# Attention of two half heads: one full-array product for the scores and one per key tile for the values

### What is the reference?

```python
# first block: chunks of 64 queries see their own chunk and the 8 before them
s = jnp.einsum('bhnqd,bhnkd->bhnqk', qc, kb).astype(jnp.float32) * (Dh ** -0.5) + bias[:, None]
s = jnp.where(valid[:, None, :], s, -jnp.inf)
p = jax.nn.softmax(s, axis=-1).astype(v.dtype)
o = jnp.einsum('bhnqk,bhnkd->bhnqd', p, vb)
...
# second block: a neighbourhood on a grid, 4 rows of 64 columns
s = jnp.einsum('bhrcd,bhrikd->bhrcik', qg.astype(jnp.float32),
               k_blk.astype(jnp.float32)) * scale + bias[None]
p = jax.nn.softmax(s.reshape(b, NA_HEADS, rows, GRID_W, kr * GRID_W), axis=-1)
p = p.reshape(b, NA_HEADS, rows, GRID_W, kr, GRID_W)
o = jnp.einsum('bhrcik,bhrikd->bhrcd', p, v_blk.astype(jnp.float32))
```

### What does the change do?

The two halves of the keys are written side by side into a buffer `keys` of 2 x 256 columns: columns of head 0 hold data in partitions 0 to 63 and zeros elsewhere, columns of head 1 the other way round. One product with the full 128-partition query tile gives the scores of both heads next to each other in `psS`. The buffer is `sqb`, which is set to zero ahead of each loop. The bias is added for both heads in one instruction. The probability transposes are ordered by key tile instead of by head, so that the transposed probabilities of both heads for one key tile lie side by side; one product per key tile with both heads' values (128 columns of weights) gives a 128 x 512 result, of which the two off-diagonal quarters are not used. The results are taken from the two other quarters, with one copy and one subtraction per head.

```diff
+        keys = sqb
+        both_heads = psS[:, :].rearrange("p (h t) -> p h t", h=2)
...
-                    for h, bank in enumerate((psS, psX)):
-                        q0 = 64 * h
-                        done = nc.tensor.matmul(bank[:, 0:nk], wk(6)[q0:q0 + 64, a * P:(a + 1) * P],
-                                                wk(7)[q0:q0 + 64, 0:nk], start=True, stop=True)
-                    done.then_inc(S(f"scores_full{x}"), 1)
+                    nc.tensor.matmul(psS[:, 0:2 * nk], wk(6)[:, a * P:(a + 1) * P], keys[:, :, 0:nk], start=True, stop=True)\
+                      .then_inc(S(f"scores_full{x}"), 1)
...
             def prob_transposes(x):
-                parts = [(0, 0), (0, 1), (1, 1)] if x == 1 else [(0, 0), (0, 1), (1, 0), (1, 1)]
                 def job(i):
 
                     pe.wait_ge(S(f"probs_ready{x}"), i * 2 + 2)
-                    for h, bank in enumerate((psT, psX)):
-                        for n, (k, q) in enumerate(parts):
+                    for k, bank in enumerate((psT, psX)):
+                        parts = [(h, q) for h in range(2) for q in range(k if x == 1 else 0, NT)]
+                        for n, (h, q) in enumerate(parts):
                             done = nc.tensor.transpose(bank[:, n * P:(n + 1) * P], probs[:, q, h, k * P:(k + 1) * P], ident[:, :])
                         done.then_inc(S(f"pT_full{x}"), 1)
...
-                    pe.wait_ge(S(f"pT_ready{x}"), i * 3 + 3)
+                    pe.wait_ge(S(f"pT_ready{x}"), i * 2 + 2)
                     av = head_value(1, i) if x == 1 else near_value(i)
-                    for h in range(2):
-                        nc.tensor.matmul(psS[64 * h:64 * h + 64, 0:T], av[:, 0, 64 * h:64 * h + 64],
-                                         pT[:, 0:2, :] if h == 0 else wk(6), start=True, stop=False, skip_group_check=True)
-                    for h in range(2):
-                        dst = psS[64 * h:64 * h + 64, :]
-                        if x == 1:
-                            done = nc.tensor.matmul(dst[:, P:T], av[:, 1, 64 * h:64 * h + 64],
-                                                    pT[:, 2, :] if h == 0 else wk(7)[:, 0:P],
-                                                    start=False, stop=True, skip_group_check=True)
-                        else:
-                            done = nc.tensor.matmul(dst[:, 0:T], av[:, 1, 64 * h:64 * h + 64],
-                                                    pT[:, 2:4, :] if h == 0 else wk(7),
-                                                    start=False, stop=True, skip_group_check=True)
+                    t0 = P if x == 1 else 0
+                    nc.tensor.matmul(psS[:, :], av[:, 0, :], pT[:, :, :], start=True, stop=False, skip_group_check=True)
+                    done = nc.tensor.matmul(both_heads[:, :, t0:T], av[:, 1, :], work[:, 6:8, 0:T - t0],
+                                            start=False, stop=True, skip_group_check=True)
                     done.then_inc(S(f"attended{x}"), 1)
...
             def high_of_attention(x, i, X):
                 act.wait_ge(S(f"attended{x}"), i + 1)
-                act.activation(X[:, ds(i + HEADS, 1), 0:T], psS[:, 0:T].rearrange("p (a t) -> p a t", a=1),
-                               ACT.Copy).then_inc(S(f"ybh_ready{x}"), 1)
+                for h in range(2):
+                    half = slice(64 * h, 64 * h + 64)
+                    act.activation(X[half, ds(i + HEADS, 1), 0:T], both_heads[half, h:h + 1, :], ACT.Copy)\
+                       .then_inc(S(f"ybh_ready{x}"), 1)
...
-                for h, bank in enumerate((psS, psX)):
-
-                    c1 = P * a + T - 1
-                    rel = bias[:, h, c1:(c1 - nk if c1 >= nk else None):-1]
-                    link(V.scalar_tensor_tensor(probs[:, a, h, 0:nk], bank[:, 0:nk], AT_SCALE, rel, ALU.mult, ALU.add))
+                c1 = P * a + T - 1
+                rel = bias[:, :, c1:(c1 - nk if c1 >= nk else None):-1]
+                link(V.scalar_tensor_tensor(probs[:, a, :, 0:nk], psS[:, 0:2 * nk].rearrange("p (h n) -> p h n", h=2), AT_SCALE, rel,
+                                            ALU.mult, ALU.add))
...
+            def key_halves(p, i, c, b, t, bank, s, value):
+
+                tile_sum(p, i, c, b, t, bank, wk(7))
+                link(V.tensor_tensor(keys[0:64, 0, :], wk(7)[0:64, :], rs[0:64, :], ALU.mult))
+                mark(V.tensor_tensor(keys[64:P, 1, :], wk(7)[64:P, :], rs[64:P, :], ALU.mult), s, value)
+
+            link(V.memset(keys[:, :, :], 0.0))
...
-                        scaled_tile(p, i, 3, b, 3, bank, wk(7), S("k_z"), i + 1)
+                        key_halves(p, i, 3, b, 3, bank, S("k_z"), i + 1)
...
+                if b == 7:
+                    dve.wait_ge(sq_added, 2 * KD)
+                    dve.wait_ge(sq2_added, KD)
+                    link(V.memset(keys[:, :, :], 0.0))
...
-                        scaled_tile(p, i, 1, b, 1, bank, wk(7), S("k_z2"), i + 1)
+                        key_halves(p, i, 1, b, 1, bank, S("k_z2"), i + 1)
```

More of the change, by code:

```diff
@@ L826, in softmax_exp, with evac_pT @@
                     ins.then_inc(S(f"exp_done{x}"), 1)
[L828 to L832, removed]
-                else:
-                    act.activation(wk(6), psX[:, 0:T], ACT.Copy).then_inc(S(f"pT_ready{x}"), 1)
-                    act.activation(wk(7)[:, 0:(n - 2) * P], psX[:, T:n * P], ACT.Copy).then_inc(S(f"pT_ready{x}"), 1)
+            def evac_pT(k, x, i):
+                act.wait_ge(S(f"pT_full{x}"), i * 2 + k + 1)
+                if k == 0:
+                    ins = act.activation(pT[:, :, :].rearrange("p a t -> p (a t)"), psT[:, :], ACT.Copy)
+                else:
+                    n = P if x == 1 else T
+                    ins = act.activation(work[:, 6:8, 0:n], psX[:, 0:2 * n].rearrange("p (h t) -> p h t", h=2), ACT.Copy)
+                ins.then_inc(S(f"pT_ready{x}"), 1)
             def high_of_attention(x, i, X):
                 act.wait_ge(S(f"attended{x}"), i + 1)
-                act.activation(X[:, ds(i + HEADS, 1), 0:T], psS[:, 0:T].rearrange("p (a t) -> p a t", a=1),
-                               ACT.Copy).then_inc(S(f"ybh_ready{x}"), 1)
+                for h in range(2):
+                    half = slice(64 * h, 64 * h + 64)
+                    act.activation(X[half, ds(i + HEADS, 1), 0:T], both_heads[half, h:h + 1, :], ACT.Copy)\
+                       .then_inc(S(f"ybh_ready{x}"), 1)
             for i in range(p.iters):
@@ L1276, in low_of_attention @@
             def low_of_attention(x, i, X):
-                dve.wait_ge(S(f"ybh_ready{x}"), i + 1)
-                mark(V.tensor_tensor(X[:, ds(i + HEADS, 1), T:2 * T], psS[:, 0:T].rearrange("p (a t) -> p a t", a=1),
-                                     X[:, ds(i + HEADS, 1), 0:T].bitcast(F32), ALU.subtract), S(f"yb_ready{x}"), i + 1)
+                for h in range(2):
+                    half = slice(64 * h, 64 * h + 64)
+                    dve.wait_ge(S(f"ybh_ready{x}"), i * 2 + h + 1)
+                    ins = V.tensor_tensor(X[half, ds(i + HEADS, 1), T:2 * T], both_heads[half, h:h + 1, :],
+                                          X[half, ds(i + HEADS, 1), 0:T].bitcast(F32), ALU.subtract)
+                    if h:
+                        mark(ins, S(f"yb_ready{x}"), i + 1)
+                    else:
+                        link(ins)
+            def key_halves(p, i, c, b, t, bank, s, value):
[3 more added lines that the diff above has]
+            link(V.memset(keys[:, :, :], 0.0))
             p = ph["vals1"]
```

### What does the profiler show before the change?

The page is one execution under the profiler, slowest core; times in us unless marked ns, Lnnn a source line. Parts: engine busy times, 40 slices in busy tenths (PEclk is TensorE's granted clock), DMA queues, the critical chain, the costliest instruction groups (busy, mean ns, idle before and its releaser), DMA issues.

```text
span 2827.2 us, 42014 instructions
## 1 busy us (share of the span) xinstructions
PE 2808.4 (99%) x15978; PEld 2422.0 (86%) x15978; DVE 2147.9 (76%) x3223; ACT 1518.7 (54%) x2250; POOL 127.6 (5%) x121
## 2 busy tenths in 40 slices
PE   9999999999999999999999999999999999999998
PEld 6888888888888888888888888888888888888887
DVE  5688788888677777777786676778778887777876
ACT  5556665566444444444465555556555555555554
POOL 0000000100100000000050000000000000000002
PEclk9999999999999999999999999999999999999999
DMA  7555454446565565555565655555556655555553
GB/s 266 183 162 168 157 175 157 162 164 192 174 201 192 183 192 193 184 191 191 185 215 194 192 170 183 185 175 185 188 184 187 196 189 190 188 189 189 188 191 121
DMA packets 157304, 521.21 MB, mean 184 GB/s; under 512 B 28976, under 2 KB 31408, under 8 KB 156976
## 3 DMA queue, kind: packets, MB, share of 16 engines
q1 hardware_dynamic: 155952, 516.26, 56.3%
q10 hardware_dynamic: 1152, 2.27, 0.2%
HBM read 516.37 MB, written 2.10 MB: 183 GB/s over the span
## 4 chain that ended last, share of the span: by engine, by line
PE 99%; ACT 0%; DVE 0%; DMA 0%; issue 0%; ACTq 0%; SPq 0%; DVEq 0%
PE acc L380 40%; PE acc L385 20%; PE psT L380 9%; PE psX L380 9%; PE psT L385 4%; PE psX L385 4%; PE acc_first L380 1%; PE psA L513 1%; PE acc L413 1%; PE acc L415 1%; PE acc L414 1%; PE psS L543 1%; PE acc L424 1%; PE acc_first L385 1%; PE psE L413 1%; PE psA L413 1%
## 5 line engine op out<-in xcount | busy, mean ns | idle before, releaser
L1192 DVE TENSOR_TENSOR w_lo<-w_raw,w_hi 128x1024 fp32r<-128x1024 f32 (+1 forms) x960 | 1171.9, 1226 | 308.3 <-ACT w_hi L741 278.1
L741 ACT ACTIVATE w_hi<-w_raw 128x1024 fp32r<-128x1024 f32 (+1 forms) x960 | 1003.5, 1053 | 474.7 <-PE acc L380 241.1
L380 PE MATMUL acc<-XU,w_hi 128*128 128x512 f32 x2784 | 904.8, 397 | 0.5 <-DVE work L1198 0.5
L380 PE MATMUL acc<-XY,w_hi 128*128 128x512 f32 x2080 | 674.8, 398 | 0.0
L385 PEld LDWEIGHTS acc<-XU,w_lo 128*128 128x128 f32 x2784 | 523.9, 188 | 120.7
L385 PE MATMUL acc<-XU,w_lo 128*128 128x256 f32 x2784 | 547.6, 278 | 0.0
L385 PEld LDWEIGHTS acc<-XY,w_lo 128*128 128x128 f32 x2080 | 392.1, 189 | 92.5 <-DVE XY L1380 2.4
L380 PEld LDWEIGHTS acc<-XU,w_hi 128*128 128x128 f32 x2784 | 436.3, 189 | 6.6 <-issue 2.6
L385 PE MATMUL acc<-XY,w_lo 128*128 128x256 f32 x2080 | 410.3, 279 | 2.1 <-DVE XY L1380 2.1
L380 PEld LDWEIGHTS acc<-XY,w_hi 128*128 128x128 f32 x2080 | 324.9, 189 | 8.4 <-issue 5.6
L746 ACT ACTIVATE cross<-acc 128x256 f32<-128x256 f32 x238 | 91.0, 382 | 308.1 <-PE acc L380 308.1
(11 more groups left out here) (322 smaller groups left out, 2982.9 us busy)
## 6 DMA issues: line engine op xcount, KB each, us to landing
w_raw<-in_weights SPq DMA_DIRECT2D x956, 512.0 KB, 3.7
bias<-in_rel_bias SPq DMA_DIRECT2D x8, 384.0 KB, 4.1
bias<-in_rpb_back SPq DMA_DIRECT2D x32, 96.0 KB, 5.8
w_raw<-in_weights SPq DMA_DIRECT2D x8, 384.0 KB, 3.0
hT<-in_x_t SPq DMA_DIRECT2D x8, 256.0 KB, 7.8
G<-in_norm_rows SPq DMA_DIRECT2D x1, 1024.0 KB, 7.8
out_dram<-G SPq DMA_DIRECT2D x2, 512.0 KB, 3.8
out_dram<-G ACTq DMA_DIRECT2D x2, 384.0 KB, 4.7
```

Source lines behind the costliest of these rows:

```text
L380: return nc.tensor.matmul(bank[:, :], hi[:, k, col:col + P], X[:, k0 + k, :], start=first and k == 0, stop=last and k == nk - 1 and k % 2 ...
L741: act.activation(w_hi[s][:, 0:n], w_raw[s][:, 0:n], ACT.Copy).then_inc(hi_done, 1)
L1192: V.tensor_tensor(w_lo[s][:, 0:n], w_raw[s][:, 0:n], w_hi[s][:, 0:n].bitcast(F32), ALU.subtract).then_inc(lo_ready, 1)
```

### How fast was the old version?

| | |
|---|---|
| time, median of 3 | 2828.4 us (2828.14 to 2828.52) |
| profiled execution: its time / its span | 2829.39 us / 2827.2 us |
| TensorE products busy | 2808.4 us (99%) |
| TensorE weight loads busy | 2422.0 us (86%) |
| VectorE busy | 2147.9 us (76%) |
| ScalarE busy | 1518.7 us (54%) |
| chain that ended last | PE 99% |
| granted TensorE clock | 0.998 of full speed |
| 100 to 600 us (in `heads1`) | PE 497.89, DVE 409.02, ACT 309.68 us busy of 500.00 |
| 1570 to 1920 us (in and behind `heads2`) | PE 350.00, DVE 247.56, ACT 190.39 us busy of 350.00 |

### Did it help?

Change in run time: +0.16%.

The changed kernel takes 2832.36 us (median of 20 runs, 2831.83 to 2835.16) against 2828.48 us (20 runs): the ratio is 1.0016, 95% interval 1.0009 to 1.0022, so it is slower by 2.5 to 6.2 us. The profiled execution of after took 2835.14 us with a span of 2832.8 us, 5.6 us above the span before.

What follows compares the result with a forecast made beforehand. It took TensorE, busy 99%, as the bound: +0.16 us per head in the first loop and +0.60 us in the second, +6.1 us over eight heads, plus 0.5 us at the first branch, gave 2835 us, range 2831 to 2839.5 us.

Steps and rivals of the forecast that it cites:

- the bound in the loops: Both head loops: TensorE, busy 99% of the span, sets the time; VectorE and ScalarE keep idle time.
- Columns against loads: Both loops: adds up TensorE's columns, 0.43 us per 256 full-array fp32 columns, and unhidden loads; +6.1 us over eight heads.
- 256-column scores: Scores in both loops: 512 columns streamed, 0.86 us with loads hidden, against 0.82 us before; +0.04 us.
- the second loop's probability products: Second loop: 1,024 columns streamed, 1.72 us, against 1.20 us before, of which 0.86 us columns; +0.52 us per head.
- the excess: Time of old half products beyond their columns, taken from second-loop rows and used to estimate the first loop, +0.16 us per head.
- 128-column scores: First loop, scores of the query tile that sees 128 keys: from 0.61 to 0.43 us.
- the probability products: First loop, estimated with the same excess: from 0.99 to 1.29 us per head.
- the old scores' 0.39 us besides columns: Old scores, 0.82 us for two heads: 0.43 us of columns and 0.39 us of loads that nothing hides.
- a loss of over 0.2%: Whole kernel: changed kernel slower by over 0.2%, chance 0.59; within 0.2% had 0.36.
- the second copy and subtraction at the first branch: First branch, where TensorE waits for the last head: 0.5 us added; elsewhere these operations lie off the path.
- full throughout: Whole kernel: TensorE runs at the full granted clock.
- The other side: Long fp32 products at 0.235 us a pass save about 0.7 us a head and loop: about 2818 us; faster by over 0.2%: 0.05.

### Why was the prediction right, and where its sizes were off?

**The main cause.** The kernel became slower, 2832.36 against 2828.48 us, because the joined probability products stream both heads' columns one after the other, where the old half products streamed two heads at once on the two halves of the array. In the second loop that stretch takes 0.51 us more per head pair, in the first 0.30 us, together 6.5 us in eight pairs each; the joined scores give back 0.9 us of it. With the old probability products, one copy and one subtraction per pair put back beside the joined scores, the kernel took 2826.46 us, 5.9 us less. With half the columns in the joined products and all else as in the changed kernel, it took 2823.01 us, 9.35 us less, and the stretch fell from 2.18 to 1.33 us.

**TensorE alone sets the sum.** The prediction took it as the bound in the loops and left out ScalarE and VectorE. With the two copies and the two subtractions of a pair merged into one each, the kernel took 2833.84 us, no less than the changed kernel, and its loops lost the same 0.14 and 0.54 us per head pair, so that was right.

**Columns against loads.** The prediction charged 0.43 us per 256 full-array columns with the loads hidden, and charged the old half products their columns and, besides, the time of their stretch that columns did not explain. For 256-column scores it said +0.04 us, and it was +0.03 us; for the second loop's probability products +0.52 us, and it was +0.51 us. For the first loop it had no rows of its own and carried the excess over: -0.18 us for the 128-column scores (measured -0.19 us) and +0.30 us for the probability products (measured +0.30 us). Summed, it said +0.16 and +0.60 us per pair, and the traces show +0.14 and +0.54 us: 5.4 us instead of 6.1 us. The prediction called the old scores' 0.39 us besides columns loads that nothing hides. The trace of before has about 0.10 us too much at each of four steps: from the high product ahead to the first pass of the scores, to their second pass, to the high product behind and to its low ones (starts 1588.01, 1588.34, 1588.65, 1588.97 and 1589.30). Whether the loads or the change from full to half array cost it stays open; the sum takes the size alone.

**The joined scores are no loss.** Alone they saved 0.15 us per pair in the first loop and cost 0.04 us in the second; the kernel with them alone took 2826.46 us, ratio 0.9992 with an interval of 0.9983 to 1.0001, not clearly faster than before.

**What was off.** The prediction gave 0.59 to a loss of over 0.2%; the measured ratio is 1.0016, a loss within 0.2%, to which it gave 0.36. It forecast 6.6 us more; the trace of the changed kernel shows 5.6 us and the median 3.9 us. In the trace, 0.7 us of the difference lie in the loops. For the second copy and subtraction at the first branch it added 0.5 us. That wait came, 0.5 us, but the wait ahead of it shrank from 2.1 to 1.8 us, and across the branch the traces of the changed kernel lost nothing more than that of before (-0.1 to -0.2 us). And it did not foresee that a wait for VectorE behind the second loop grew from 0.5 to 0.8 us, in all three traces of the changed kernel; why it grew stays open.

The step from 5.6 to 3.9 us fits the clock. The prediction took it for full throughout, which left out a stretch of 3.4 us at half clock behind the first branch's wait, already there in the trace of before; half of 3.4 us is 1.7 us. The trace of the kernel with one copy and one subtraction per pair, which has the changed kernel's TensorE work and no such stretch, gained 1.75 us across the branch against that of the changed kernel. In 36 executions of the changed kernel the mean granted clock was 0.999 in 22 (median 2832.25 us) and 0.998 in 14 (median 2834.24 us); in all 48 executions of before run beside the experiments it was 0.998 (median 2828.65 us). So, at equal mean clock, the change costs 5.6 us, as in the traces, and the median of 3.9 us holds about 2 us that fit executions without that stretch. The mean sorts only roughly: it also counts about 6 us (before) and 8.5 us (changed) at half clock at the end of the span, where TensorE has next to nothing left to do. That it is this stretch in the changed kernel's shorter executions is argued and not shown, since all three of its traces have it. That the median lies within the stated 2831 to 2839.5 us follows from the loops, which were right in mechanism and nearly in size; the wait that was not foreseen made up by chance for a part of what the loops and the branch had too much.

**The other side.** The way to a faster kernel that the prediction named, a 512-column fp32 pass at 0.235 us, did not occur: the two products of 512 columns started 0.86 us apart, two passes of 0.43 us.

### What carries over to other kernels?

Before two half-array products that run side by side are joined into one full-array product with zeros, compare twice the columns at the full price with the old columns and the time around them: here the joined form won at 128 columns per head (0.42 against 0.61 us), was about even at 256 (0.85 against 0.82 us) and lost where each head's two half products stood in one row (1.71 against 1.20 us). Read a product's price from the distance between plain products on both sides, since starts and durations in between overlap. And where one engine is busy 99%, fewer instructions on the others need not help: here one copy and one subtraction less per pair left the loss in the loops at 0.14 and 0.54 us.

### What did the runs show of the hardware that was not expected?

The half products' time besides columns is about the same however many stand in a row, which fits a price per change between half and full array and not per product: 0.39 us for one score tile, for 128 columns (0.61 less 0.22 us) as for 256 (0.82 less 0.43 us), and 0.34 us for four half products in a row (1.20 less 0.86 us). The scores use half the rows of the array and the probability products half its columns, so the two prices are of different kinds, and no run has several score tiles in a row.

The fall of the granted clock to half behind the wait of 1.8 to 2.4 us at the first branch came in six of eight traces: in those of before, of the changed kernel (three times), of the joined probability products with the old scores and of the joined products with half the columns it is there; in those of the joined scores with the old probability products and of one copy per pair it is not, though TensorE waited 2.1 and 1.8 us there. Why the changed kernel's executions showed a mean clock of 0.999 more often than those of before stays open.
